# Two transformer blocks on eight cores: own part reordered, item loads split around raw weights, stick-breaking transposes in the outputs' bank

**Profile.** The page is one execution under the profiler, slowest core; times in us unless marked ns, Lnnn a source line. Parts: engine busy times, 40 slices in busy tenths (PEclk is TensorE's granted clock), DMA queues, the critical chain, the costliest instruction groups (busy, mean ns, idle before and its releaser), DMA issues.

```text
span 518.3 us, 7301 instructions; the slowest of 8 cores (509.9 to 518.3 us)
## 1 busy us (share of the span) xinstructions
PE 472.9 (91%) x2724; PEld 339.4 (65%) x2724; DVE 234.0 (45%) x521; ACT 214.9 (41%) x453; POOL 181.5 (35%) x221
## 2 busy tenths in 40 slices
PE   6989989999987999997999999599998776999995
PEld 5769767788755777775667788498587452533331
DVE  1577735442444279987547631160355544200001
ACT  3743345443443266655376620246523633210010
POOL 3869753465221342754421355254030220000000
PEclk9989999999999999999999999799999977999999
DMA  8723798313020202202200889967774999889993
GB/s 211 228 72 138 142 228 200 121 53 102 11 82 0 82 3 79 81 2 83 81 1 5 216 252 328 358 190 202 247 285 162 254 333 355 302 274 313 324 350 156
DMA packets 38095, 89.47 MB, mean 173 GB/s; under 512 B 9077, under 2 KB 19866, under 8 KB 32684
## 3 DMA queue, kind: packets, MB, share of 16 engines
q1 hardware_dynamic: 37236, 86.82, 53.8%
q10 hardware_dynamic: 600, 1.39, 1.0%
q0 software_dynamic: 224, 0.79, 0.6%
HBM read 86.58 MB, written 4.50 MB: 176 GB/s over the span
## 4 chain that ended last, share of the span: by engine, by line
PE 62%; DMA 14%; DVE 8%; ACT 6%; SPq 4%; issue 3%; POOL 1%; DVEq 0%; ACTq 0%
PE psum L1262 31%; DMA RAW<-in_w_in_dram 5%; PE psum L1739 5%; DMA own_weights<-in_own_weights_dram 5%; PE psum L1438 2%; PE psum L1482 2%; PE psum L1457 2%; PE psum L1408 2%; PE psum L1511 2%; SPq L1125 2%; PE psum L1702 2%; DMA decay_scratch<-fox_c 2%; PE psum L1550 1%; DMA RAW<-in_w_out_dram 1%; PE psum L1764 1%
## 5 line engine op out<-in xcount | busy, mean ns | idle before, releaser
L1262 PE MATMUL psum<-WR,XT 128*128 128x512 f32 (+2 forms) x1140 | 271.2, 385 | 3.1 <-POOL WR L2562 2.2
L1262 PEld LDWEIGHTS psum<-WR,XT 128*128 128x128 f32 x1140 | 200.2, 191 | 38.5 <-POOL WR L2562 3.3
L2562 POOL TENSOR_TENSOR WR<-RAW,WR 128x256 fp32r<-128x256 f32 (+2 forms) x192 | 147.8, 798 | 182.1 <-ACT WR L1803 182.0
L1803 ACT ACTIVATE WR<-RAW 128x512 fp32r<-128x512 f32 (+2 forms) x96 | 54.5, 587 | 54.4 <-DMA RAW<-in_w_in_dram 25.1
L2595 POOL TENSOR_TENSOR own_st<-own_st,st 128x1 f32<-128x1 f32 (+1 forms) x5 | 2.9, 579 | 120.0 <-DVE own_st L2174 95.6
L1739 PE MATMUL psum<-own_weights,X 128*64 128x512 f32 (+1 forms) x192 | 38.8, 559 | 0.1
L1919 ACT ACTIVATE prob<-prob,st 128x256 f32<-128x256 f32 (+3 forms) x48 | 25.2, 527 | 31.9 <-DVE st L2338 23.0
L2595 POOL TENSOR_TENSOR st<-st 128x8 f32<-128x8 f32 (+1 forms) x14 | 23.7, 1696 | 22.7 <-DVE st L2261 19.2
L1739 PEld LDWEIGHTS psum<-own_weights,X 128*64 128x64 f32 x192 | 13.4, 137 | 22.8 <-issue 22.5
L1457 PE MATMUL psum<-ident_sb,prob 128*128 128x128 f32 x108 | 17.8, 279 | 7.9 <-DVE keys_sb L2279 4.3
L1457 PEld LDWEIGHTS psum<-ident_sb,prob 128*128 128x128 f32 x108 | 12.2, 140 | 16.1 <-DVE keys_sb L2279 5.6
(11 more groups left out here) (290 smaller groups left out, 657.4 us busy)
## 6 DMA issues: line engine op xcount, KB each, us to landing
own_weights<-in_own_weights_dram SPq DMA_DIRECT2D x41, 1024.0 KB, 11.1
RAW<-in_w_in_dram SPq DMA_DIRECT2D x7, 1024.0 KB, 6.0
RAW<-in_w_in_dram SPq DMA_DIRECT2D x13, 512.0 KB, 5.1
own_weights<-in_own_weights_dram SPq DMA_DIRECT2D x8, 768.0 KB, 13.9
RAW<-in_w_out_dram SPq DMA_DIRECT2D x4, 1024.0 KB, 6.2
RAW<-in_w_in_dram SPq DMA_DIRECT2D x4, 768.0 KB, 9.9
x_T_raw<-in_x_T_dram SPq DMA_DIRECT2D x8, 256.0 KB, 9.7
x_and_h<-in_x_dram SPq DMA_DIRECT2D x1, 2048.0 KB, 10.9
```

The source lines that it names most:

```text
L1262: last = pe.matmul(outp, stationary(x), moving(y), start=start and n == 0, stop=stop and n == 2)
L1803: act.activation(WR[:, s % RING, 0, 0:w], RAW[:, g % 2, q, 0:w], ACT.Copy).then_inc(w_hi, 1)
L2562: last = pool.tensor_tensor(WR[:, s % RING, 1, lo:hi], RAW[:, g % 2, q, lo:hi], WR[:, s % RING, 0, lo:hi].bitcast(F32), ALU.subtract)
```

**Old kernel.**

| what | before |
| --- | --- |
| median of 3 runs | 521.57 us (521.1 to 522.98) |
| profiled execution: its time, its span | 520.14 us, 518.3 us |
| spans of the cores | 509.9 to 518.3 us |
| busy: PE, DVE, ACT, POOL | 472.9, 234.0, 214.9, 181.5 us |
| 120 to 180 us: PE busy, granted clock | 54.20 of 60 us, 1.00 |
| 300 to 320 us: DMA share, GB/s | 0.98, 311 |
| 320 to 340 us: PE busy, granted clock | 14.61 of 20 us, 0.83 |
| 400 to 440 us: PE busy, granted clock | 29.13 of 40 us, 0.83 |
| 440 to 480 us: PE busy, DMA share, GB/s | 39.25 of 40 us, 0.90, 295 |

**Task.**

```python
hn = rms_norm(x, norm_gain); proj = hn @ w_in
o_fox  = forgetting_attention(...)      # softmax with decay
o_moba = moba_attention(...)            # blocks + relative bias
o_sb   = stick_breaking_attention(...)  # log_sigmoid, suffix sums
o_swa  = swa_sink_attention(...)        # band of 128, sinks
x = x + (concat(o * silu(gate))) @ w_out
```

```python
proj = rms_norm(h) @ w_in_2             # q, 6 x keys/values, gates, u, v
kc, vc = compress_tokens(k_c), compress_tokens(v_c)   # overlapping blocks -> 2-layer MLP
o = g0 * o_cmp + g1 * o_slc + g2 * o_win
gm = gelu(u) * (w_s @ layer_norm(gelu(v)) + b_s)
h = h + rms_norm(concat(o, gm) @ w_out_2)
h = h + rms_norm((silu(h' @ w_gate) * (h' @ w_up)) @ w_down)
```

**Modification.** In OWN_PLAN and OWN_REST the transposes of the selected keys come earlier and the blocks of the compression behind them, and the steps of the softmax, hidden layer and layer norm are in another order. The four transposes of stick-breaking queries and keys use the outputs' bank OB and its semaphores instead of TR, and start one quarter earlier with two quarters between them. The transposes of the band attention have times of their own, and the moba outputs come two quarters later. Of the first five items of own weights, SyncE issues two ahead of the first raw weights of the second projection and three behind, with four small loads.

```diff
 PLAN = {
-    "fox": ..., "moba": (152, 12, (0, 3, 9), 3, 4, 15), "swa": ..., "qt_sb": (161, 3),
+    "fox": ..., "moba": (152, 12, (0, 3, 9), 3, 4, 17), "swa": ..., "qt_sb": (160, 2), "qt_swa": (211, 217, 229, 233),
...
-    45: [("qt", "slc", 0), ("blocks",)],
-    48: [("qt", "slc", 1)],
-    52: [("qt", "slc", 2)],
-    54: [("qt", "slc", 3)],
+    45: [("qt", "slc", 0)],
+    46: [("qt", "slc", 1)],
+    48: [("qt", "slc", 2)],
+    50: [("qt", "slc", 3), ("blocks",)],
     57: [("so", "slc", 0)],
     59: [("so", "slc", 1), ("coef", "slc", 0)],
-    63: [("so", "slc", 2), ("coef", "slc", 1), ("ln_a",), ("so", "slc", 3), ("ms", "ln"), ("coef", "slc", 2)],
-    63.5: [("hidden", 0), ("hidden", 1), ("hidden", 2), ("ln_b",), ("coef", "slc", 3)],
+    62: [("so", "slc", 2)],
+    63: [("so", "slc", 3)],
+    63.5: [("coef", "slc", 1), ("hidden", 0), ("coef", "slc", 2), ("hidden", 1), ("ln_a",), ("to", "slc", 0), ("coef", "slc", 3), ("hidden", 2), ("ms", "ln")],
 }
 OWN_REST = [
-    ("to", "slc", 0), ("qt", "win", 0), ("to", "slc", 1), ("hidden", 3), ("qt", "win", 1), ("to", "slc", 2), ("hid_t",), ("qt", "win", 2),
-    ("to", "slc", 3), ("cmpkv",), ("qt", "win", 3), ("oo", "slc"), ("so", "win", 0), ("so", "win", 1), ("coef", "win", 0), ("cs",),
-    ("to", "win", 0), ("so", "win", 2), ("coef", "win", 1), ("cs_b",), ("sv",), ("to", "win", 1), ("so", "win", 3), ("coef", "win", 2),
-    ("ct",), ("mt", 0), ("to", "win", 2), ("coef", "win", 3), ("out2", 0), ("to", "win", 3), ("co",), ("oo", "win"), ("xm",), ("gains",),
+    ("qt", "win", 0), ("to", "slc", 1), ("ln_b",), ("qt", "win", 1), ("hidden", 3), ("to", "slc", 2), ("qt", "win", 2), ("to", "slc", 3), ("hid_t",),
+    ("oo", "slc"), ("qt", "win", 3), ("cmpkv",), ("so", "win", 0), ("sv",), ("so", "win", 1), ("coef", "win", 0), ("cs",), ("so", "win", 2),
+    ("coef", "win", 1), ("mt", 0), ("to", "win", 0), ("so", "win", 3), ("cs_b",), ("coef", "win", 2), ("to", "win", 1), ("coef", "win", 3),
+    ("out2", 0), ("ct",), ("to", "win", 2), ("co",), ("to", "win", 3), ("oo", "win"), ("xm",), ("gains",),
...
+        def qt_bank(name):
+            return (OB, o_in, o_out) if name == "sb" else (TR, tr_in, tr_out)
...
             def load_first_items():
                 sp.wait_ge(sc_out, nth["S", "swa", 3, 1] + 1)
+                load_item(0)
+                load_item(1)
+            def load_other_items():
                 sp.wait_ge(o_in, nth["OP", "swa", 1] + 1)
-                for i in range(EARLY_SLOTS - 2):
+                for i in range(2, EARLY_SLOTS - 2):
                     load_item(i)
...
                 index["in2", 0, 0]: [load_first_items],
+                index["in2", 0, 1]: [load_other_items],
...
-                    wait_tr(step)
+                    bank, full, _ = qt_bank(name)
+                    if name == "sb":
+                        pe.wait_ge(o_out, nth[step])
+                    else:
+                        wait_tr(step)
...
-                        last = pe.transpose(TR[:, P * q:P * q + P], src, ident[:, :])
-                    last.then_inc(tr_in, 1)
+                        last = pe.transpose(bank[:, P * q:P * q + P], src, ident[:, :])
+                    last.then_inc(full, 1)
```

More of the change, by code:

```diff
@@ L188 @@
     "norm_fox": (42, 11, 7, 5), "norm_moba": (104, 7, 3, 21), "norm_swa": (196, 6, 4, 11), "logf": 63, "C": (72, 76),
-    "fox": (90, 14, (0, 7, 10), 3, 4, 17), "moba": (152, 12, (0, 3, 9), 3, 4, 15), "swa": (240, 7, (0, 3), 3, 4, 10), "qt_sb": (161, 3),
+    "fox": (90, 14, (0, 7, 10), 3, 4, 17), "moba": (152, 12, (0, 3, 9), 3, 4, 17), "swa": (240, 7, (0, 3), 3, 4, 10), "qt_sb": (160, 2), "qt_swa": (211, 217, 229, 233),
     "sb": (174, 11, 3, 8, 12, 18, 3), "gates1": (228, 260), "gx_out1": (235, 0), "xt_out1": (256, 0), "out1": (69,),
@@ L353, in make_timeline @@
             on(start + step * t + lag_b, ("qb", name, t))
-            on(start + step * t + lag_b + lag_q, ("qt", name, t))
+            on(PLAN["qt_swa"][t] if name == "swa" else start + step * t + lag_b + lag_q, ("qt", name, t))
     on(PLAN["logf"], ("logf",))
@@ L492, in kind @@
             return "sc"
+        if step[:2] == ("qt", "sb"):
+            return "o"
         if k in PARTS and step[1] < PARTS[k] - 1:
@@ L864, in hybrid_two_block_kernel @@
         HIGH_BY_ACT = ("moba",)
+        def qt_bank(name):
+            return (OB, o_in, o_out) if name == "sb" else (TR, tr_in, tr_out)
         def high_parts(eng, step):
             _, name, t = step
-            eng.wait_ge(tr_in, nth[step] + 1)
+            bank, full, _ = qt_bank(name)
+            eng.wait_ge(full, nth[step] + 1)
             if t == 0:
@@ L880, in high_parts @@
             for part, dst in enumerate((Q1[name], K1[name])):
-                to, src, scale = dst[:, 0, :, P * t:P * t + P], TR[:, 256 * part:256 * part + 256].rearrange("p (j n) -> p j n", j=2), gain_of(name, part)
+                to, src, scale = dst[:, 0, :, P * t:P * t + P], bank[:, 256 * part:256 * part + 256].rearrange("p (j n) -> p j n", j=2), gain_of(name, part)
                 last = eng.activation(to, src, ACT.Copy, scale=scale) if eng is nc.scalar else eng.tensor_scalar(to, src, scale, None, ALU.mult)
@@ L1489, in _ @@
                     if h == 0 and g == 0:
-                        pe.wait_ge(tr_out, nth["qt", "sb", 3] + 1)
+                        pe.wait_ge(o_out, nth["qt", "sb", 3] + 1)
                     bank = SC[nth[step] % 2]
@@ L1882, in _ @@
                     if (phase, ch) == ("in1", 5):
-                        act.wait_ge(tr_in, nth["qt", "sb", 3] + 1)
+                        act.wait_ge(o_in, nth["qt", "sb", 3] + 1)
                     if (phase, ch) == ("in1", 6):
@@ L2231, in _ @@
                     if (phase, ch) == ("in1", 5):
-                        dve.wait_ge(tr_in, nth["qt", "sb", 3] + 1)
+                        dve.wait_ge(o_in, nth["qt", "sb", 3] + 1)
                     if (phase, ch) in (("in1", 0), ("in2", 0)):
@@ L2270, in _ @@
                     _, name, t = step
-                    dve.wait_ge(tr_in, nth[step] + 1)
+                    bank, full, empty = qt_bank(name)
+                    dve.wait_ge(full, nth[step] + 1)
                     tok = slice(P * t, P * t + P)
@@ L2278, in _ @@
                         for part, dst in enumerate((Q1[name], K1[name])):
-                            last = dve.scalar_tensor_tensor(out=dst[:, 1, :, tok], in0=TR[:, 256 * part:256 * part + 256].rearrange("p (j n) -> p j n", j=2),
+                            last = dve.scalar_tensor_tensor(out=dst[:, 1, :, tok], in0=bank[:, 256 * part:256 * part + 256].rearrange("p (j n) -> p j n", j=2),
                                                             scalar=gain_of(name, part), in1=dst[:, 0, :, tok].bitcast(F32), op0=ALU.mult, op1=ALU.subtract)
@@ L2298, in _ @@
                                                         in1=v[:, 0].bitcast(F32), op0=ALU.mult, op1=ALU.subtract)
-                    last.then_inc(tr_out, 1)
+                    last.then_inc(empty, 1)
                 elif what == "logf":
```

**Forecast.** TensorE bounds the kernel, busy for 472.9 of 518.3 us, and gains must pass the weight stream at the end. The terms 8.4 + 1.4 + 2 + 2 = 13.8 us, less 2.5 us, gave 510.3 us, range 504 to 517.

**Effect.** Run time went down by 2.5%.

| what | before | changed |
| --- | --- | --- |
| median, same chip | 522.28 us (4 runs, lowest 521.1) | 508.85 us (4 runs, 506.67 to 510.04) |
| ratio to before | | 0.9745, 95% interval 0.9699 to 0.9792 |
| profiled execution: its time, its span | 520.14 us, 518.3 us | 506.67 us, 504.9 us |
| spans of the cores | 509.9 to 518.3 us | 498.9 to 504.9 us |

The change makes the kernel 2.55% faster, about 13.3 us. Many executions of four of the experiments were disturbed by a lower clock over a part of the first block, so the lowest time is quoted where no interval stands, and the stages are read outside of that part.

What follows compares the result with a forecast made beforehand.

Steps and rivals of the forecast that it cites:

- first mechanism: Start of the second projection: with two items ahead, not five, raw weights land near 319 us, before TensorE wants them.
- the new order of the core's own attention: Late own part, behind the second projection: the late order fills part of the softmax chain's gaps, counted as 2 us.
- 1.4 for the selected keys: Late own part: keys ahead of the blocks frees at most the 1.4 us wait on the keys.
- one line's wait of 3.9 us: Late own part: gaps of the softmax chain, 3.9 us at one line, of which 2 us were counted as gain.
- The first block: Stick-breaking transposes leave the shared bank: up to 4.3 us of waiting transposes freed, 2 counted as the other bank has owners.
- The split of the item loads: Start of the second projection: three items moved behind the raw weights save 5.4 + 3.0 = 8.4 us, all on the path.
- the slow products: Second projection, behind the gap: twelve products take 5.07 us at the lower clock, later 2.11; 3.0 us to be won.
- The end: Last stretch: already bound by the weight stream about as much as by TensorE, so 2.5 us are taken off the gain.
- split into gains that pass and gains that do not: Whole kernel: a shift at 330 us should pass the end; what is won after 400 us may be lost there.
- The way to the other side: Late items and weights only move the gap on; other-bank transposes hold up output products: about 524 us; slower 0.05.

**Why the prediction was right in its time and wrong in most of its terms.**

The prediction, 510.3 us (504 to 517), held the measured 508.85 us. Its direction and its first mechanism were right, but its terms were off by amounts that cancelled, so that the close hit is in good part luck.

**Main cause.** The largest part of the gain is the new order of the core's own attention behind the second projection: that stage fell from 53.4 to 43.5 us in the median core, 9.9 us. With that order alone taken back the stage took 50.8 us and the kernel 516.07 us. The prediction had 2 us for this and 1.4 for the selected keys (that wait fell by 0.9). The step that failed is how the stage was read: one line's wait of 3.9 us was counted, though TensorE idled for 10.2 us there, and the granted clock was not counted at all, though it was 0.83 for 400 to 440 us in the kernel before. In the kernel before, TensorE spent 22.2 us of that stage at 1.2 GHz in the median core, behind a series of gaps of 1 to 2 us, and in the changed kernel 6.8 us. The stage on core 0 of the kernel before (start and end, length, busy times of PE, PEld, DVE, ACT and POOL, granted clock, DMA share, GB/s):

```profile
395.00:448.40 53.40, 43.20 (x252) 26.14 (x250) 22.69 (x81) 19.59 (x44) 6.49 (x6) 0.78 0.86 288
```

In the changed kernel the same core took 43.50 us, with TensorE busy for 37.19 at a granted clock of 0.92. With the old order and 28 dummy products in the gaps, the clock stayed at its upper level and the stage took 46.9 us on every core: at least 6.5 us of the 53.4 were the clock's, as the dummies take time too. The new order takes 41.5 us where the clock stays up, 5.4 less. Five of the eight cores still fall for 6.8 us and take 43.5 to 43.8, and one falls for 3.4 and takes 42.0, so the median core loses 2.0 of it again: 6.5 + 5.4 - 2.0 = 9.9.

The clock's effect is of the kind that the Trainium skill describes (TensorE: Matmul & The Clock Gate, HAM oscillation): TensorE waits between bursts of matmuls, the array falls to half rate, and the next burst starts slow. The trace agrees, and its waits were short ones, of 1 to 2 us. The penalty by the formula of the Trainium skill, time throttled x (1 - K/N) (same page, Terms), would be an estimated 23.9 x 0.5 = 12 us for core 0 of the kernel before. The measurements are lower: putting the clock up with dummies won 6.5 us, and in the changed kernel, without any, cores with 6.8 us at the lower clock took 2.0 to 2.3 us more than those with none, where the formula would give an estimated 3.4. A reading of this, not shown by a run: part of the slow time is idle, and part of the slow work hides waits that a fast TensorE would have had.

**The first block** was to give 2 us through the stick-breaking transposes' own bank, and gave 6.0. The mechanism was right: the probabilities' transposes waited 4.3 us for the keys' copies, and that wait is gone. With only the bank taken back 1.9 us of it returned and the stage grew by 2.7 us, so the bank is worth 2.7 and not 2. The step that failed is that nothing was counted for the new times of the stick-breaking, band and moba steps: taking them back too cost another 2.6 us, on the two cores that kept the full clock. They took off the other 2.4 us of that wait, and the suffix products' wait of 3.4 us on the band's keys fell to 0.6. (The rest of the 6.0 is within what the cores differ by, 226.6 to 228.7 us.)

**The split of the item loads** was to give 8.4 us, and net it gives far less. The gap of up to 5.4 us and the slow products behind it did vanish: the first raw weights of the second projection were on their way for 5.72 us, with two items ahead of them, and not for 15.89, with five. ScalarE takes them at

```profile
311.76 0.53 ACT L1821 ACTIVATE WR<-RAW 128x384 fp32r<-128x384 f32 x1 [5.23 <-DMA RAW<-in_w_in_dram]
```

That was 5.5 us in the median core. The prediction had read the slowest core, whose gap of 5.4 us was the longest (2.9 to 4.2 on the others) and whose time at the lower clock there was twice theirs. It also put 3.0 us on the slow products, where the trace has about 2.6: twelve took 5.07 us at the lower clock, and the next 24, at the full one, 4.86. And of the 5.5 us, 4.1 come back in the two stages that follow, which leaves 1.4 between the kernel before and the changed one. With all five items put ahead of the raw weights again, the start of the second projection took 7.4 us more and what follows took 4.4 us less, which leaves 3.0.

What the prediction missed is the next thing in line. TensorE now comes to the transposes of the core's own rows earlier than these are there, and waits 3.9 us on the traced core, 1.6 to 3.3 on the others. GpSimd gathers them from memory and waits itself for the store of the rows:

```profile
its engine sat idle before it (us, times) until:
  DMA h_scratch<-x_and_h: 7.0, 1
```

In the kernel before GpSimd waited 0.9 us there and TensorE not at all. It is not only that TensorE is earlier: the store is also longer on its way. In the rows below, the last time of the SPq row is the issue of the rows' second half, and the time of the POOL row is the start of the gather that waits for it. First the kernel before, then the changed one:

```profile
L1160 SPq DMA_DIRECT2D h_scratch<-x_and_h x2: 377/1150/1922, 322.2 to 340.9; - x2
L2570 POOL DMA_INDIRECT h_chunk<-h_scratch,rows_index_sb x1: 1216/1216/1216, 346.0 to 346.0; - x1
```

```profile
L1173 SPq DMA_DIRECT2D h_scratch<-x_and_h x2: 377/488/600, 318.2 to 325.0; - x2
L2589 POOL DMA_INDIRECT h_chunk<-h_scratch,rows_index_sb x1: 1217/1217/1217, 336.2 to 336.2; - x1
```

That is 5.1 us before and 11.2 now, 6.1 us more, which is more than TensorE's wait. In the changed kernel this store is issued 18.6 us behind the three items that were moved, and what was issued in between, two more items and the first half of the rows among it, lands until 332.95 us. The stage with this wait took 12.4 to 14.7 us on the cores of the changed kernel, up to 18.0 on those of the runs that keep the split and take something else back, and 10.6 to 10.9 on every core without the split. That the queue is the cause of the longer way was not tested by itself.

**The end** was to take back 2.5 us, as the stream of weights bounds it nearly as much as TensorE does. That was the right mechanism with half its size: the stage to the end grew by 4.8 us. On the traced cores TensorE waits 4.6 us for the last weights where it had waited 0.5 (so TensorE, and not the weights, still bound that stretch before), and the last item is 29.15 us on its way instead of 24.19. The row of 440 to 480 us (busy times, granted clock, DMA share, GB/s) shows why:

```profile
440.00:480.00 40.00, 40.00 (x206) 14.86 (x204) 1.66 (x3) 3.85 (x5) 0.54 (x1) 1.00 1.00 327
```

The DMA engines are busy throughout, at 327 GB/s, where they were at 0.90 and 295 GB/s before. The same 89.47 MB have to pass in less time. With the late order taken back, the stage to the end shrank to 37.9 us again. The prediction's split into gains that pass and gains that do not was right too: with the first block's gain taken back the stage to the end kept its length (42.3 us), and about half of what was gained after 400 us was lost at the end. The Trainium skill says that descriptors are consumed in ring order on each DMA engine (DMA: Bandwidth & Descriptors, Queues, rings and completion order); the trace agrees, since raw weights issued at 306.02 us, with two items ahead of them, were taken by ScalarE at 311.76 us, and those issued at 312.72 us behind five took 15.89 us.

**The way to the other side**, a gap that only moves on, came true in part: some 4 us of the split's gain turned into the wait for the own rows and the slower products that follow it. It was far from enough for a slower kernel.

**What to carry to other kernels.**

Read a stage by three numbers of the same cut (length, TensorE's idle time, time at the lower clock) and not by its longest wait: here gaps of 1 to 2 us, 10.2 us in all, cost at least 6.5 us more by the clock. Before a gain is booked, look for the next thing that TensorE would reach earlier, a gather or a stream of weights, and what a load that is moved back will now stand ahead of; here 8.9 us of 21.4 were given back. And cut all cores, since the slowest core's gap is not the median core's.

**What was not expected of the hardware.**

With 28 dummy products in six gaps, 5.9 us of idle time remained in the stage and the clock never fell, on any of eight cores; the lengths agreed within 0.02 us. Without them the same code took 49.8 us on the cores that were at the lower clock for 10.2 us, and 52.2 to 53.4 us on those with 20.5 us. So a stage with many short gaps also varies from core to core, and the slowest core sets the kernel's time.
